# Hybrid decoder layer on eight cores: the first part rebuilt tile by tile, and three changes of order further on

**Trace summary.** The page is one execution under the profiler, slowest core; times in us unless marked ns, Lnnn a source line. Parts: engine busy times, 40 slices in busy tenths (PEclk is TensorE's granted clock), DMA queues, the critical chain, the costliest instruction groups (busy, mean ns, idle before and its releaser), DMA issues.

```text
span 1826.1 us, 26519 instructions; the slowest of 8 cores (1820.0 to 1826.1 us)
## 1 busy us (share of the span) xinstructions
PE 1774.4 (97%) x9940; PEld 942.1 (52%) x9940; DVE 788.1 (43%) x1215; ACT 505.4 (28%) x935; POOL 133.9 (7%) x139
## 2 busy tenths in 40 slices
PE   5999999999899999999999999999999999999997
PEld 3464545444444556555555555565656564644443
DVE  6555415825523511242424151515151515167886
ACT  6645335645611410000000000000000000006787
POOL 1002221222000000000000000000000000000000
PEclk9999999999999999999999999999999999999999
DMA  9951587176564272534344343525243433476332
GB/s 265 245 118 36 164 205 145 34 141 105 168 154 65 42 125 47 87 53 76 64 69 70 61 79 53 87 47 91 48 83 57 72 67 65 77 140 121 92 86 92
DMA packets 66772, 177.91 MB, mean 97 GB/s; under 512 B 27476, under 2 KB 28884, under 8 KB 62808
## 3 DMA queue, kind: packets, MB, share of 16 engines
q0 software_dynamic: 28960, 108.60, 36.0%
q1 hardware_dynamic: 37400, 67.10, 11.7%
q10 hardware_dynamic: 288, 0.52, 0.1%
HBM read 259.90 MB, written 18.87 MB: 153 GB/s over the span
## 4 chain that ended last, share of the span: by engine, by line
PE 93%; DMA 3%; DVE 1%; ACT 1%; issue 1%; SPq 1%; ACTq 0%; DVEq 0%; POOLq 0%
PE pf L282 90%; DMA arena<-xp 2%; PE pf L287 1%; DMA arena<-w_k 1%; SPq L2478 0%; PE pf L462 0%; PE pf L450 0%; PE pf L390 0%; PE pf L483 0%; DMA arena<-arena 0%; PE pf L342 0%; SPq L2425 0%; PE pf L520 0%; DVE arena L1641 0%; PE pf L484 0%
## 5 line engine op out<-in xcount | busy, mean ns | idle before, releaser
L282 PE MATMUL pf<-arena 128*128 128x512 bf16 (+2 forms) x8904 | 1698.0, 353 | 7.8 <-DVE arena L1911 2.3
L282 PEld LDWEIGHTS pf<-arena 128*128 128x128 bf16 x8904 | 867.3, 98 | 814.1 <-issue 28.1
L1828 DVE TENSOR_TENSOR arena<-pf,arena 128x384 bf16<-128x384 f32 x132 | 73.6, 558 | 606.9 <-PE pf L282 606.9
L1127 ACT ACTIVATE arena<-pf 128x384 bf16<-128x384 f32 x132 | 64.8, 491 | 894.5 <-PE pf L282 894.5
L1838 DVE TENSOR_TENSOR arena<-pf,arena 128x512 f32<-128x512 f32 x396 | 271.5, 691 | 64.5 <-DVE arena L1838 50.9
L2294 POOL DMA_DIRECT2D arena<-w_f x44 | 30.9, 702 | 679.1 <-PE pf L282 650.1
L287 PE MATMUL pf<-arena 128*128 128x128 bf16 x556 | 42.2, 230 | 19.6 <-DVE arena L1486 9.1
L287 PEld LDWEIGHTS pf<-arena 128*128 128x128 bf16 x556 | 36.8, 103 | 28.9 <-issue 23.1
L1486 DVE SCALAR_TENSOR_TENSOR arena<-arena 128x2048 bf16<-128x2048 f32 x17 | 39.9, 2349 | 17.0 <-ACT arena L869 16.9
L1798 DVE TENSOR_TENSOR arena<-pf,arena 128x512 f32<-128x512 f32 x36 | 24.4, 688 | 44.9 <-PE pf L282 44.9
L2337 POOL TENSOR_TENSOR arena<-arena 128x1024 f32<-128x1024 f32 x16 | 30.5, 1905 | 135.2 <-ACT arena L974 135.2
(11 more groups left out here) (169 smaller groups left out, 823.0 us busy)
## 6 DMA issues: line engine op xcount, KB each, us to landing
arena<-w_f POOLq DMA_DIRECT2D x44, 1024.0 KB, 12.9
arena<-w_f POOLq DMA_DIRECT2D x11, 2048.0 KB, 16.0
arena<-xm SPq DMA_DIRECT2D x18, 1024.0 KB, 10.5
arena<-w_tok POOLq DMA_DIRECT2D x8, 2048.0 KB, 24.3
arena<-xp SPq DMA_DIRECT2D x8, 1024.0 KB, 18.3
arena<-st SPq DMA_DIRECT2D x16, 512.0 KB, 5.2
sso<-arena SPq DMA_DIRECT2D x16, 512.0 KB, 2.9
arena<-w_out POOLq DMA_DIRECT2D x4, 2048.0 KB, 22.0
```

The lines of the kernel that those rows point to most:

```text
L282: mm = nc.tensor.matmul(o, lhsT=lhs(k), rhs=rhs(k), start=k == 0, stop=k == nk - 1)
L1127: nc.scalar.activation(out=m.sg[q % 2][:, 0:n], in_=src[:, 0:n], func=AF.Silu).then_inc(s.act_sg.mark(u, c, gi, drains=("f1", u, c, gi, 0) ...
L1828: nc.vector.tensor_tensor(out=m.hT[fb % 2][:, j, t0 * 128:t1 * 128], in0=src[:, 0:n], in1=m.sg[q % 2][:, 0:n], op=ALU.mult).then_inc(s.dve ...
```

**Old kernel.**

| what | value |
|---|---|
| time, median of 3 runs | 1830.7 us (1827.73 lowest) |
| profiled execution: its own time | 1827.18 us |
| its span, slowest core (all cores) | 1826.1 us (1820.0 to 1826.1) |
| TensorE (PE) matmul busy | 1774.4 us, 97% of the span |
| VectorE (DVE) busy | 788.1 us, 43% |
| ScalarE (ACT) busy | 505.4 us, 28% |
| GpSimd (POOL) busy | 133.9 us, 7% |
| chain that ended last | PE 93%, DMA 3%, DVE 1%, ACT 1%, issue 1% |
| DMA busy share, first two of 40 slices | 9 and 9 tenths |

**Computes.**

```python
def hybrid_layer(h, p_l, s0, g_mix, w_in, w_a2, b_a, g_gla_norm, ...):
    a = rmsnorm(h, g_mix)
    z = a @ w_in
    q, k, v, r, alow, u, vg = split_cols(z, IN_SIZES)
    log_a = jax.nn.log_sigmoid((alow @ w_a2 + b_a).astype(jnp.float32)) / GLA_TAU
    o, s_new = gla_recurrence(q, k, v, log_a, s0)             # heads of 128 keys, 256 values
    o = rmsnorm(o, g_gla_norm).reshape(Bn, T, GLA_WIDTH) * jax.nn.silu(r)
    u = jax.nn.gelu(u)
    vn = layernorm(jax.nn.gelu(vg), g_gmlp_ln, b_gmlp_ln)
    m = rmsnorm(chunk_spatial_gate(u, vn, w_s, b_s), g_gmlp_out)
    h = h + jnp.concatenate([o, m], axis=-1) @ w_out
    f = rmsnorm(h, g_ffn)
    gate, up = split_cols(f @ w_ffn_in, (D_FF, D_FF))
    h = h + (jax.nn.silu(gate) * up) @ w_ffn_out
    pe = rmsnorm(p_l @ w_ple, g_ple)
    h = h + pe * jax.nn.sigmoid(rmsnorm(h, g_ple_gate) @ w_ple_gate)
    return h, s_new, vn
# y = rmsnorm(h, g_final), for the prompt (4 x 2048 tokens) and the samples (128 x 8 tokens)
```

**Modification.** First part: the small loads (g_mix, the low-rank weights) are issued by ScalarE's queue, so that SyncE's starts with the tokens. The low-rank gate and the first block of keys are computed for one tile of 128 tokens at a time, as soon as that tile is transposed. The logarithm of the decay is taken for each of its four chunks on its own instead of once for all four. ScalarE takes two of the copies of transposed tiles. Keys' weights are asked for one token tile earlier, and the core's own tiles from the third on only when the second half of the values' weights has landed. Norms of the own tiles are spread over the later copies, and PSUM banks are dealt anew. Further on: each tile's attention product stands between its two gate products; the sample tile's position mixing comes after the first two blocks of the output projection; and in the embedding branch the first products, the load of its weights, the load of a ScalarE table and half of a final product have other places.

```diff
...
     "gm": (0, 1, 2, 3), "S": (4, 5), "U": (0, 1, 2, 3),
-    ("al", "p1"): 4, ("la", "p1"): (5, 0, 1, 2), ("k", "p1"): (3, 4, 5, 0),
-    ("al", "p0"): 1, ("la", "p0"): (2, 3, 4, 5), ("k", "p0"): (0, 1, 2, 3),
+    ("al", "p1"): 4, ("la", "p1"): (0, 1, 2, 4), ("k", "p1"): (3, 5, 0, 2),
+    ("al", "p0"): 4, ("la", "p0"): (4, 6, 7, 4), ("k", "p0"): (1, 3, 5, 0),
     ("al", "s"): 0, ("la", "s"): (1, 2, 3, 0), ("k", "s"): (4, 5, 1, 2), ("q", "s"): (0, 4, 0, 4), ("v", 8): (3, 5),
...
-    def normed(g):
-        for t in TILES[g]:
+    def normed(g, *ts):
+        for t in ts or TILES[g]:
             if g in ("p1", "p0"):
+                if t in (2, 3):
+                    pe.wait_ge(s.act_xt, s.act_xt.at("p", t, 0))
                 pe.wait_ge(s.dve_xt, s.dve_xt.at("p", t, 1))
...
         return bank[:, 0:128 * len(TILES[g])].rearrange("p (t j) -> p t j", j=128)
+    def pieces(o, lhs, g, ts):
+        for t in ts:
+            i = t - TILES[g][0]
+            normed(g, t)
+            for k in range(16):
+                mm = nc.tensor.matmul(o[:, 128 * i:128 * i + 128], lhsT=lhs(k), rhs=m.apT[:, PREV_SLOT[g] + i, k, :],
+                                      start=k == 0, stop=k == 15)
+        return mm
+    def alow_of(g, *ts):
+        if ts[0] == TILES[g][0]:
+            take(BANK["al", g], "al", g)
+            pe.wait_ge(s.pool_init, s.pool_init.at("walow4"))
+        mm = pieces(ps.ap[BANK["al", g]], lambda k: m.walow4[:, k, :], g, ts)
+        if ts[-1] == TILES[g][-1]:
+            mm.then_inc(ps.mark("al", g), 1)
+    def keys_of(g, c, *ts):
+        if ts[0] == TILES[g][0]:
+            take(BANK["k", g][c], "k", g, c)
+            pe.wait_ge(s.ld_wk[c], s.ld_wk[c].at())
+        mm = pieces(ps.ap[BANK["k", g][c]], lambda k: m.Wc[0][:, c, k, :], g, ts)
+        if ts[-1] == TILES[g][-1]:
+            mm.then_inc(ps.mark("k", g, c), 1)
...
     gain_rows()
-    for t in (4, 5, 6, 7):
-        x_tr("p", t, 0, 1)
-    alow("p1")
+    x_tr("p", 4, 0, 1)
+    x_tr("p", 5, 0, 1)
+    alow_of("p1", 4)
+    x_tr("p", 6, 0, 1)
+    alow_of("p1", 5)
+    x_tr("p", 7, 0, 1)
+    alow_of("p1", 6)
+    keys_of("p1", 0, 4, 5, 6)
+    alow_of("p1", 7)
+    keys_of("p1", 0, 7)
     x_tr("p", 0, 0, 1)
-    keys("p1", 0)
-    x_tr("p", 1, 0, 1)
     decay("p1")
     keys("p1", 1)
+    alow_of("p0", 0)
+    keys_of("p0", 0, 0)
+    x_tr("p", 1, 0, 1)
+    alow_of("p0", 1)
+    keys_of("p0", 0, 1)
+    keys("p1", 2)
     x_tr("p", 2, 0, 1)
-    keys("p1", 2)
+    alow_of("p0", 2)
+    keys_of("p0", 0, 2)
+    kd_tr("p1", 0)
     x_tr("p", 3, 0, 1)
+    alow_of("p0", 3)
     keys("p1", 3)
-    alow("p0")
-    kd_tr("p1", 0)
+    keys_of("p0", 0, 3)
     decay("p0")
-    keys("p0", 0)
+    keys("p0", 1)
     kd_tr("p1", 1)
-    keys("p0", 1, 2, 3)
+    keys("p0", 2, 3)
     kd_tr("p0", 0)
...
         gates_r(t, 0)
-        if t == 0:
-            attention(0)
+        attention(t)
         gates_r(t, 1)
-        if t > 0:
-            attention(t)
         state(t)
...
             mn_tr(t - 4)
-    mixing(8)
     for t in range(8):
         o_proj(t, 0, 1)
+        if t == 0:
+            mixing(8)
         if t < 4:
...
     g_tr(1, 1)
-    gate(0, 0, 1, 3, 2)
+    gate(0, 0)
     embed(0, 0, 1, 2, 3)
+    gate(0, 1, 3, 2)
     gate(1, 0)
...
+    def log(g, *cs):
+        for c in cs:
+            log_a(g, c)
+            act.wait_ge(s.act_dec, s.act_dec.at("e", g, c))
+            nc.scalar.activation(out=m.la[:, c, :], in_=m.la[:, c, :], func=AF.Ln, bias=1.0).then_inc(
+                s.act_dec.mark("la", g, c), 1)
     def log_b(g):
...
         nc.scalar.copy(out=m.UT[:, d % 4, :], in_=src[:]).then_inc(s.act_ut.mark(d, drains=("U", d)), 1)
+    def xt_prev(t):
+        src = bank("xt", "p", t, 0)[:].bitcast(BF16)
+        nc.scalar.copy(out=m.apT[:, (t + 4) % 8, 0:8, :], in_=src.rearrange("p (k t) -> p k t", k=8)).then_inc(
+            s.act_xt.mark("p", t, 0, drains=("xt", "p", t, 0)), 1)
...
-        act.wait_ge(s.act_tail, s.act_tail.at("sq", 8, 2))
         act.wait_ge(s.dve_tail, s.dve_tail.at("pe", 8, 3))
...
+    nc.scalar.dma_start(out=m.grow[0:128:32, :], in_=d.g_mix.rearrange("(c n) -> c n", c=4)).then_inc(s.ld_grow.mark(by=16), 16)
+    nc.scalar.dma_start(out=m.walow, in_=d.w_al).then_inc(s.ld_walow.mark(by=16), 16)
+    nc.scalar.dma_start(out=m.wa2b, in_=d.w_a2b).then_inc(s.ld_wa2b.mark(by=16), 16)
     act.wait_ge(s.dve_init, s.dve_init.at("pcol"))
...
     gain_rows()
-    stats("p", 0, 1, 2, 3, 4, 5)
+    stats("p", 0, 1, 2, 3, 4)
     alow("p1")
-    stats("p", 6, 7)
-    for c in range(4):
-        log_a("p1", c)
-    log_b("p1")
+    log("p1", 0, 1)
+    stats("p", 5)
+    log("p1", 2, 3)
+    stats("p", 6)
+    ek_prev("p1", 0, 1)
+    stats("p", 7)
+    xt_prev(2)
+    ek_prev("p1", 2, 3)
+    kd_copy("p1", 0)
+    xt_prev(3)
+    alow("p0")
+    log("p0", 0, 1, 2, 3)
+    kd_copy("p1", 1)
     stats("m", 0)
-    square("m", 1)
-    ek_prev("p1")
-    alow("p0")
-    kd_copy("p1", 0)
-    for c in range(4):
-        log_a("p0", c)
-    log_b("p0")
-    root("m", 1)
-    stats("m", 2, 3)
-    ek_prev("p0")
-    kd_copy("p1", 1)
+    ek_prev("p0", 0, 1, 2, 3)
     kd_copy("p0", 0)
...
     xt_copy(8)
+    stats("m", 1)
     ut_copy(0)
     ut_copy(2)
-    stats("m", 4, 5)
     xt_copy(0)
...
     ut_copy(6)
+    stats("m", 2)
+    ut_copy(8)
+    stats("m", 3)
+    ut_copy(10)
+    stats("m", 4)
+    ut_copy(12)
+    stats("m", 5)
+    ut_copy(14)
     stats("m", 6)
-    ut_copy(8)
-    ut_copy(10)
-    stats("m", 7)
-    ut_copy(12)
-    ut_copy(14)
-    stats("m", 8)
     xt_copy(1)
     alow("s")
+    stats("m", 7)
     xt_copy(2)
...
     xt_copy(3)
+    stats("m", 8)
     e_sample()
...
     sigmoid(0, 0)
+    p_square(0, 0, 1, 2, 3)
+    p_root(0)
     sigmoid(0, 1)
...
     sigmoid(0, 3)
-    p_square(0, 0, 1, 2, 3)
-    p_root(0)
     p_square(1, 0, 1)
...
     sigmoid(8, 3)
+    early_root()
     h_square(8, 2, 3)
-    early_root()
     h_root(8)
...
         for c in cs:
-            dve.wait_ge(s.act_dec, s.act_dec.at("la", g))
+            if g in ("p1", "p0"):
+                dve.wait_ge(s.act_dec, s.act_dec.at("la", g, c))
+            else:
+                dve.wait_ge(s.act_dec, s.act_dec.at("la", g))
             dve.wait_ge(s.dve_init, s.dve_init.at({"s": "m8 0", "m0": "m128 0", "m1": "m128 0"}.get(g, "ones")))
...
     xt_prev(4)
+    xt_prev(5)
     norm("p", 2)
-    xt_prev(5)
+    xt_prev(6)
     norm("p", 3)
-    xt_prev(6)
     xt_prev(7)
-    norm("p", 4, 5)
+    norm("p", 4)
+    scan("p1", 0, 1)
+    norm("p", 5)
     xt_prev(0)
+    scan("p1", 2, 3)
+    suffix("p1")
+    xt_prev(1)
     norm("p", 6)
-    xt_prev(1)
+    decayed_keys("p1", 0, 1)
     norm("p", 7)
     xt_prev(2)
-    scan("p1", 0)
     xt_prev(3)
-    scan("p1", 1, 2, 3)
-    suffix("p1")
+    decayed_keys("p1", 2, 3)
     norm("m", 0)
-    decayed_keys("p1", 0, 1, 2, 3)
     scan("p0", 0, 1, 2, 3)
     suffix("p0")
-    norm("m", 1, 2)
     decayed_keys("p0", 0, 1, 2, 3)
-    norm("m", 3)
+    norm("m", 1)
     ut_copy(1)
-    norm("m", 4)
     ut_copy(3)
     xt_main(8)
-    norm("m", 5)
     ut_copy(5)
...
     xt_main(0)
+    norm("m", 2)
+    ut_copy(9)
+    norm("m", 3)
+    ut_copy(11)
+    norm("m", 4)
+    ut_copy(13)
+    norm("m", 5)
+    ut_copy(15)
     norm("m", 6)
-    ut_copy(9)
-    ut_copy(11)
-    norm("m", 7)
-    ut_copy(13)
-    ut_copy(15)
-    norm("m", 8)
     clear_q()
     first_state()
-    xt_main(1, 2, 3)
+    xt_main(1, 2)
+    norm("m", 7)
+    xt_main(3)
     scan("s", 0, 1, 2, 3)
     keys("s", 0, 1, 2, 3)
+    norm("m", 8)
     xt_main(4)
...
         g_inverse(t)
+    p_sum(0)
+    p_norm(0, 0, 1, 2, 3)
+    mix(0, 0, 1)
     g_norm(4)
+    mix(0, 2, 3)
     g_norm(5)
-    p_sum(0)
-    p_norm(0, 0)
-    mix(0, 0)
-    p_norm(0, 1)
-    mix(0, 1)
-    p_norm(0, 2, 3)
-    mix(0, 2, 3)
     p_sum(1)
...
         h_inverse(t - 1)
-        finish(t - 1)
+        finish(t - 1, 0)
+        if t < 8:
+            finish(t - 1, 1)
         mix(t, 2)
...
         mix(t, 3)
+        if t == 8:
+            finish(7, 1)
         if t < 8:
...
     def load_ple():
-        filled("f2", NFB - 1, 8, 3)
+        filled("f2", NFB - 2, 8, 3)
         nc.gpsimd.dma_start(out=m.wple, in_=d.w_ple.rearrange("a p n -> p a n")).then_inc(s.ld_wple.mark(by=16), 16)
...
     masks()
-    load_keys(0, 1)
-    load_keys(1, 3)
-    load_keys(2, 5)
-    load_keys(3, 6)
+    load_keys(0, 0)
+    load_keys(1, 2)
+    load_keys(2, 4)
+    load_keys(3, 5)
     load_v(0)
...
     load_pg(3)
+    load_ple()
     load_pg(2)
-    load_ple()
     for t in range(2, NT):
...
-    load(m.grow[0:128:32, :], d.g_mix.rearrange("(c n) -> c n", c=4), s.ld_grow.mark(by=16))
-    load(m.walow, d.w_al, s.ld_walow.mark(by=16))
-    for n in range(7):
+    for n in range(8):
         x_prev(n)
-    load(m.wa2b, d.w_a2b, s.ld_wa2b.mark(by=16))
-    x_prev(7)
-    for n in range(NT):
+    x_main(0)
+    x_main(1)
```

(55 more changed lines are left out.)

**Forecast.** TensorE was taken to bound the kernel, busy for 1774.4 of 1826.1 us, with about 52 us idle to win. The terms 3 + 6 - 2 + 5 + 2 = 14 us off 1830.7 gave 1817 us, between 1805 and 1829.

**Outcome.** The edit cost 0.71% of the run time.

The kernel after takes 1842.34 us (median of 4 runs, 1841.66 to 1842.77) against 1830.05 us before; the ratio is 1.0071, 95% interval 1.0051 to 1.0091. It is slower by 0.7%, by the ratio 13 us. Differences between kernels are read from the ratios, 0.01 being 18.3 us.

A forecast was written before the change was run, and what follows sets the result against it.

The forecast's parts named there:

- 3 us gained at the start: Start of the kernel: TensorE's waits of 9.1 us for the first normed tile and 5.8 us for copies shrink by 3 us.
- 6 us by doing gates and keys of the second group while transfers run: Before the last keys' weights land: one gate and one block of keys of p0 done earlier, 6 us gained.
- Nine microseconds of gain: First part up to the state's products: the start's 3 us and the 6 us for p0's gate and keys.
- the 5 us for 16 products: p0's gate and keys: about 5 us more each way of 16 products, from a measured 5.15 us; counted as 6 us.
- The way to the other side: Own tiles and queries' weights late, tiles waiting for norms, new bank order: 20 us over the gains, 1837 us; no separate chance.
- 2 us had been taken off for it: After the state's products: own tiles held back behind the values' weights may come late, 2 us lost.
- The middle: Sample tile's position mixing: its 5.2 us wait for one copy goes with two output projection blocks ahead, 5 us gained.
- The end: Last chain: half of the seventh tile's 2.61 us final product and a likely table load of 1.06 us go, some 2 us.
- 7 us to the first part: First part: the terms 3 + 6 - 2 for start, p0's earlier gate and keys, and own tiles held back.

**Why the prediction was wrong.**

The prediction was 1817 us, 14 us faster; the kernel took 1842.34 us, 13 us slower than before by the ratio (1.0071).

**Main cause.** The rebuilt first part made TensorE, ScalarE and VectorE wait for each other in turn. Each engine runs its own program in a fixed order, and the new orders put an instruction that waits for another engine ahead of work that was ready. On core 5 TensorE was idle for 38.8 us before the state's products began, against 22.6 us before the change, and those products began at 97.9 us instead of 79.6. With the order mended at three places and everything else of the change kept (products tile by tile, logarithms by chunk, transfers), they began at 80.2 us and the kernel took 1821.33 us. The three places: the last gate of the first group ahead of the keys that wait for their weights, with three squares of previous tokens moved forward; each transpose of the second group one product ahead of the gate that reads it, with two PSUM banks swapped; and the first own tile's square ahead of the second group's gate. Against the later changes alone (1817.95 us with the old first part) the rebuilt first part costs some 24 us, and mending its order gave back 19 us by the ratios, 21 by the medians.

**The step that failed: 3 us gained at the start, and 6 us by doing gates and keys of the second group while transfers run.** The sum counted products moved out of the tail of the chain and took their inputs as ready. They were not. At the start, g_mix on ScalarE's queue beside the tokens held TensorE for 8.1 us instead of 3.1, and the first transposes came 3.0 us later on core 5 (1.9 us in the mean of eight cores); with the small loads issued ahead of the tokens again they started as early as before. Then, on ScalarE, the first group's gate had been put ahead of the square of the sixth token tile. TensorE does the last tile of that gate only behind keys whose weights landed at 34.3 us, so ScalarE stood idle for 12.87 us, and that square started at 43.55 us instead of 31.22. VectorE had that sixth tile's scaled product ahead of the copies of the fifth, so TensorE waited 5.07 us for the first tile of the second group, and again about 1 us for each later one, because each gate stood right behind the transposes whose copy it reads. Later VectorE stood for 10.71 us ahead of a norm that its scans, ready sooner, had to wait behind, which gave TensorE 5.71 us more. Nine microseconds of gain were forecast up to this point, and 18.3 us were lost. The price was high as well: the 5 us for 16 products came from a block that took 5.15 us at a granted clock of 0.69, where such a block takes 3.5 us at 1.00. The step left out was to follow ScalarE's and VectorE's programs in the diff, call by call, as the prediction followed TensorE's.

**Nothing single explains it.** With the squares alone put ahead of the gate the kernel took 1838.69 us, with the first own tile's norm alone moved behind the scans 1837.79 us, and with the small loads alone put back 1843.65 us: 2.0 and 3.7 us less than the kernel after and 2.2 us more by the ratios, and the interval of each overlaps with that of the kernel after. In each the wait that was taken away showed up a step further: 3.47 us for a PSUM bank that the last logarithm had to drain, 3.87 us for the moved norm, 4.11 us for the next small load. Neither the gate ahead of the keys nor the transposes one product ahead with the banks swapped was run by itself, so the share of each place is open. So is whether the mended order together with all small loads ahead of the tokens would beat the old first part.

**The way to the other side was half right.** The prediction put 20 us on four things together: own tiles and queries' weights that land late, tiles that wait for their norm, and banks dealt anew. The first two were small: TensorE waited 2.6 us for the queries' weights, core 5 lost 4.3 us more between the state's products and the first of the samples' queries, and without the hold on the own tiles the kernel took 1839.67 us, 0.9 us less by the ratios (2 us had been taken off for it). The waits for norms and, once the squares were moved, for a bank are among those measured above. What it did not see is the chain of them ahead of the state's products, and its range ended at 1829 us.

**The middle: the wait went, and most of it came back.** The 5.2 us wait of the sample tile's position mixing went, as forecast, but a wait of 4.0 us for the residual's adds came in the output projection. With the later changes alone the stretch from the last attention output to the SwiGLU network shortened by 3.5 us (5 forecast): TensorE's idle time fell from 6.7 to 4.8 us, and its busy time by 1.5 us at a clock of 0.99 instead of 0.98. The reordered attention products, which the prediction gave nothing, brought 2.9 us.

**The end: more than counted, but from another place.** The 2 us forecast were half of the seventh tile's final product and a table load, both taken off the last chain. That chain did shrink: the moved half takes 1.20 us on it instead of 2.61, the table load of the last root runs ahead of the squares (a sigmoid's load, which ran beside the final product before, stands on it with 1.28 us), and the last store of the sample tile is issued 13.30 us after that tile's second sigmoid instead of 14.67. But from this sigmoid to the end of the span core 5 took 17.7 us before and after; the span ended 4.4 us after the issue of that store instead of 3.1, and over the eight cores the mean is 0.7 us less. The stretch from the last SwiGLU product to the end went from 219.8 to 215.0 us because TensorE, at the start of the embedding branch, waited 0.3 us instead of 3.1 and was then busy for 2.0 us less, at a clock of 1.00 instead of 0.99. The prediction did not count that.

**Taken apart.** With the later changes alone the kernel took 1817.95 us, some 11 us less than before by the ratio. That the forecast of 1817 us nearly equals this is chance: it credited 7 us to the first part, which gave none.

**The clock.** It followed the waits and added to them. Ahead of the state's products TensorE was busy for 59.1 us on core 5 in the kernel after, at a mean granted clock of 0.93 of full speed, and for 55.4 us at 0.98 with the order mended and the same products; on the six cores whose batch of state's products the trace shows in one piece it was 58.8 to 61.0 us at 0.90 to 0.93 against 55.2 to 57.3 us at 0.98 (before the change 55.0 to 57.1 us at 0.98 to 1.00). The products right behind the 5.07 us wait ran at 0.50, the lower of the two levels (1.2 and 2.4 GHz). The Trainium skill, "TensorE: Matmul & The Clock Gate", Part 1, says that "the default state is throttled, and activity releases the throttle"; this pair agrees with it. The batch of the state's products does not show such a link: it took 15.66 us at 0.89 on core 5 before the change and 15.74 us at 0.89 in the kernel after, and with the order mended 13.97 us at 1.00 on core 5 and another but 15.66 us at 0.89 on four, so what sets its clock stays open.

**What to carry to other kernels.**

Where engines run programs in a fixed order, work moved earlier gains nothing unless each engine that feeds it reaches that feeding step earlier as well: for every moved call, list on each of the other engines what stands ahead of its producer, and what that waits for. Never put a consumer right behind its own producer's round trip through another engine, and look at the PSUM bank that it takes as at one more input. When a single undo changes little, read its trace for the wait that replaced the old one before the theory is dropped; here three places mended together gave back 19 us by the ratios, where two changes of the order tried singly gave 2.0 and 3.7 us, which their intervals do not tell from nothing. And judge a gain by where the stretch became shorter: at the end of this kernel the forecast reorder gave less than 1 us, while the stretch ahead of it became nearly 5 us shorter.

**What had not been expected of the hardware.**

The small load of 128 KB (w_al) landed 3.0 us after its issue when it stood on SyncE's queue ahead of the tokens, and 11.7 us after it on ScalarE's queue beside them, though the queue was its own. GpSimd, which spreads these weights and then issues the keys' loads, waited 11.89 us for it. The Trainium skill, "DMA: Bandwidth & Descriptors", "Queues, rings and completion order", says that each DMA engine goes round between the queues that have work, one packet at a time. The measured 11.7 us agree with engines that are shared: under a full load (DMA share 0.93 in the first 40 us) a second queue did not make the small load quick. Why it took as long as that, no run here shows.

Products of 128 columns cost little beside those of 512: at a granted clock of 1.00, 32 of them took 1.95 us, so 64, which do the same work as 16 wide ones, take 3.9 us where the 16 took 3.6 us.
